# Converting the FFN weights to bf16 in a DRAM scratch while phase 1 runs

## The chip, the cores and the metric

One Trainium2 chip, all 8 cores. Each core computes one of the 8 prompt sequences and 16 of the 128 decode samples; the program is the same on all cores, with no traffic between them. The time is device microseconds of the slowest core. The five engines are named PE (matrix), DVE (vector), ACT (activation), POOL (GpSimd) and SP (which only issues DMAs here). POOL issues DMAs as well, besides its arithmetic.

## The reference, cut to what matters

One decoder layer of width 1024 over a prompt of 16 meta tokens and 4096 tokens: a mixer (sliding-window attention beside a pooling mixer), then a convolutional FFN of inner width 2816.

```python
h = rms_norm(x, g_pre_mix);  z = h @ w_in + b_in            # q, k, v, u
mix = concat(rms_norm(attn, g_attn), rms_norm(pool, g_pool)) @ w_o
x = x + rms_norm(mix, g_post_mix)
up = rms_norm(x, g_pre_ffn) @ w_up                          # w_up: [1024, 5632] float32
c = conv_b + sum over i of up[t - 2 + i] * conv_w[i]        # causal, width 3
a = gelu(c[:, :2816]) * c[:, 2816:]
x = x + rms_norm(a @ w_down, g_post_ffn)                    # w_down: [2816, 1024] float32
```

All inputs are float32. The kernel multiplies in bf16.

## The kernel before

The kernel has a setup, a phase 0 (the decode samples' mixer), a phase 1 (the prompt's mixer) and a phase 2 (the FFN of everything). Between the phases stands `P.barrier()` (lines 651 and 935): each engine waits until every other engine and every DMA issued so far is done. The phases share the on-chip memory, so the FFN weights of phase 2 have no place there while phase 1 runs.

**Order.** The order on each engine is the order in which the Python code emits instructions; each engine runs its own list strictly in order. The helpers `P.op` and `P.dma` put the waits in: before an instruction is issued, the issuing engine waits for the last writer of what it reads and for the last writer and all readers of what it writes. A DMA counts as done when it has landed. The wait stands in the issuing engine's own list, so whatever is behind it on that engine waits too. Each DMA is line 194 in the profile and each wait of an issuer line 132.

**Phase 1** runs over 33 blocks of 128 tokens, in 9 groups ("supers"): the first has one block, the eight others have four. For a super, `stage_E` does attention (pairs of units, one pair per block) with the pooling sums of `stage_C_gen` (POOL lines 732, 735, 757, 762, each followed by a DVE operation at line 750) spread between the first pairs, and the per-block normalisations of `stage_F_gen`. Then a loop over pairs of blocks (`p0`) runs `stage_G_gen` (output projection, residual; POOL's addition at line 511, then POOL's DMA `x_scratch<-x`) together with `stage_A_gen` of the next super (norm and transposes). Then `stage_B` (projections of the next super; it starts with two POOL copies, lines 694 and 695) and `stage_D` (keys and values; POOL lines 780, 790 and 793 fill `v_aug` from `kv_sb`, a ring of two), and `load_x(si + 2)`, four SP loads of 512 KB into one tile, each of which waits for the one before it. Every normalisation sends one tiny POOL operation, line 316, between two DVE operations.

**Phase 2** starts with the weight loads (lines 940 to 959). `W_up_sb` is loaded in four column groups, of 6, 6, 5 and 5 blocks of 128 columns, each by two DMAs; the two DMAs of a group write the same buffer record, so the second waits for the first. `W_dn_sb` is loaded by two DMAs in the same relation. They are issued by POOL, read float32 and write bf16. SP meanwhile issues `g_pre_ffn_bc` and `g_post_ffn_bc` and then a chain that prepares the convolution weights: 11 pieces, each two small DMAs into the one tile `ytmp` (first `conv_w`, then, waiting for it, `conv_b`), four PE transposes (line 1155) and a DVE copy into `cwb` (line 1158). Then come the norm of block 0 (`x_in<-x_scratch`, PE line 994), 11 pieces of `sconv` of one DMA each (PE line 1173, DVE line 1177), the norm of the samples, and the first matmuls with `W_up` (line 1064), which in PE's order stand behind all of this.

Of the kernel before, what the change touches and what calls it, by code (L numbers as in the profile page):

```python
# [7 lines left out]
BF16 = mybir.dt.bfloat16  # L8
# [4 lines left out]
D = 1024  # L13
NIN = 1280
DFF = 2816
NUP = 5632
NJ = 22
# [45 lines left out]
class Ring:  # L63
# [4 lines left out]
    def next(self):  # L68
        self.i = (self.i + 1) % len(self.tiles)
        return self.tiles[self.i]  # L70
# [153 lines left out]
def build_program():  # L224
    _STOPPED[0] = False
    nc = bass.Bass("TRN2", target_bir_lowering=False)
# [26 lines left out]
    w_up = din("w_up", [D, NUP])  # L253
# [18 lines left out]
    conv_sample = dout("conv_sample", [NS, 2, NUP])  # L272

    x1d = nc.dram_tensor("x1_scratch", [(NBLK + 1) * 128, D], F32, kind="Internal").ap()
    x1d_bufs = [Buf("x1d%d" % i) for i in range(NBLK + 1)]
    outb = Buf("outs")

# [11 lines left out]
def _body(P, nc, L):  # L289
    (xp, meta, xs, ck, cv, spool, sconv, w_in, b_in, sinks, w_pool, pool_scale, g_attn, g_pool, w_o, g_pre_mix,  # L290
     g_post_mix, g_pre_ffn, g_post_ffn, w_up, conv_w, conv_b, w_down, c_ident, c_bbase, c_cinv, c_sel, c_sbias,
     y_prompt, y_sample, k_prompt, v_prompt, pool_prompt, conv_prompt, k_sample, v_sample, pool_sample, conv_sample,
     x1d, x1d_bufs, outb) = [L[k] for k in (
        "xp meta xs ck cv spool sconv w_in b_in sinks w_pool pool_scale g_attn g_pool w_o g_pre_mix "
        "g_post_mix g_pre_ffn g_post_ffn w_up conv_w conv_b w_down c_ident c_bbase c_cinv c_sel c_sbias "
        "y_prompt y_sample k_prompt v_prompt pool_prompt conv_prompt k_sample v_sample pool_sample conv_sample "
        "x1d x1d_bufs outb").split()]
    if True:

        ident_f = P.sb("ident_f", [128, 128], F32)  # L300
# [19 lines left out]
        with contextlib.ExitStack() as s01:  # L320
# [95 lines left out]
            def lockstep(gens):  # L416
                gens = list(gens)
                while gens:
                    for g_ in list(gens):
                        try:  # L420
                            next(g_)
                        except StopIteration:
                            gens.remove(g_)
# [230 lines left out]
            with contextlib.ExitStack() as s1:  # L654
# [13 lines left out]
                PT_ring = P.ring("PT", [128, 4, 2, 128], BF16, 2, s1)  # L668
                den_ring = P.ring("den", [128, 8], F32, 4, s1)

                P.op("pool", lambda e: e.memset(kT2[:], 0.0), writes=[kT2])
                P.op("pool", lambda e: e.memset(uT[:], 0.0), writes=[uT])
                P.op("pool", lambda e: e.memset(v_aug[:], 0.0), writes=[v_aug])
# [123 lines left out]
                            P.dma("pool", k_prompt, kv_sb[:, 0:128], reads=[kv_sb], writes=[outb], sembuf=kv_sb)  # L797
                            P.dma("pool", v_prompt, kv_sb[:, 128:256], reads=[kv_sb], writes=[outb], sembuf=kv_sb)

                def step(gens):  # L800
                    for g_ in list(gens):
                        try:
                            next(g_)
                        except StopIteration:
                            gens.remove(g_)

                def stage_E(si, bg):
                    blocks = supers[si]
                    nb = len(blocks)
# [57 lines left out]
                    for p in range(0, len(units), 2):  # L867
                        pair = [SM_PV_gen(u) for u in (p, p + 1) if u < len(units)]
                        while pair:
                            step(pair)  # L870
                            step(fgens)
                        for u in (p + 2, p + 3):
                            if u < len(units):
                                QK(u)
                        for _ in range(4):
                            step(bg)
                        pending_F.append(p // 2)
                        if not bg:
                            for bi in pending_F:
                                fgens.append(stage_F_gen(si, bi, attn_tiles[bi], outs[bi]))  # L880
                            pending_F = []
# [34 lines left out]
                for si, blocks in enumerate(supers):  # L916
                    nb = len(blocks)
                    has_next = si + 1 < len(supers)
                    nnb = len(supers[si + 1]) if has_next else 0
                    outs = stage_E(si, [stage_C_gen(si)])  # L920
                    _stop("p1e")
                    for p0 in range(0, max(nb, nnb), 2):
                        gens = []
                        for bi in range(p0, min(p0 + 2, max(nb, nnb))):
                            if bi < nnb:
                                gens.append(stage_A_gen(si + 1, bi))
                            if bi < nb:
                                gens.append(stage_G_gen(si, bi, outs[bi]["mix"]))
                        lockstep(gens)
                    if has_next:  # L930
                        stage_B(si + 1, nb * 128)
                        stage_D(si + 1, nb)
                        if si + 2 < len(supers):
                            load_x(si + 2)
                P.barrier()
                _stop("p1")
        with contextlib.ExitStack() as s2:
# [10 lines left out]
            for q, (j0, j1) in enumerate(WUP_GROUPS):  # L948
                for j in range(j0, j1):
                    wup_of_j[j] = wup_bufs[q]  # L950
                for hv in range(2):
                    c0, c1 = hv * DFF + j0 * 128, hv * DFF + j1 * 128
                    P.dma("pool", W_up_sb[:, :, c0:c1], w_up[:, c0:c1].rearrange("(c p) n -> p c n", p=128),
                          writes=[wup_bufs[q]])
            for j0 in range(0, NJ, 11):
                P.dma("pool", W_dn_sb[:, j0:j0 + 11, :], w_down[j0 * 128:(j0 + 11) * 128, :].rearrange("(j p) n -> p j n", p=128),
                      writes=[W_dn_sb])
            P.dma("sp", g_pre_ffn_bc[:], g_pre_ffn.partition_broadcast(128), writes=[g_pre_ffn_bc])
            P.dma("sp", g_post_ffn_bc[:], g_post_ffn.partition_broadcast(128), writes=[g_post_ffn_bc])
# [333 lines left out]
```

How the kernel before makes its waits and increments, by code:

```python
    def _wait(self, e, deps):  # L124
        for key, val in deps.items():
            if key == "e:" + e.name and not (SAME_ENGINE_SYNC and e.name in ("act", "dve", "pool")):
                continue
            if key in self.dcounts:
                val = 16 * self.dcounts[key]
            if e.waited.get(key, 0) >= val:
                continue
            e.obj.wait_ge(self.sems[key], val)
            e.waited[key] = val
# [35 lines left out]
    def op(self, eng, fn, reads=(), writes=()):  # L169
        if _STOPPED[0]:
            return None
        reads = self._bufs(reads)
        writes = self._bufs(writes)
        e = self.engs[eng]
        self._wait(e, self._collect(reads, writes))
        ins = fn(e.obj)
        e.count += 1
        ins.then_inc(e.sem, 1)
        self._commit(("e:" + eng, e.count), reads, writes)
        return ins
# [1 line left out]
    def dma(self, queue, out, in_, reads=(), writes=(), sembuf=None, **kw):  # L182
        if _STOPPED[0]:
            return None
        reads = self._bufs(reads)
        writes = self._bufs(writes)
        e = self.engs[queue]
        self._wait(e, self._collect(reads, writes))
        if sembuf is None:
            sembuf = (list(writes) + list(reads))[0]
        elif isinstance(sembuf, Tile):
            sembuf = sembuf.b
        key = self._dsem(sembuf, queue)
        ins = e.obj.dma_start(out=out, in_=in_, **kw)
        ins.then_inc(self.sems[key], 16)
        self.dcounts[key] += 1
        self._commit((key, 16 * self.dcounts[key]), reads, writes)
        return ins
```

## Time and profile before

| | us |
|---|---|
| median of 2 runs (2636.39 to 2636.88) | 2636.63 |
| the profiled execution | 2641.01 |
| its slowest core, first to last instruction | 2639.4 |
| the other seven cores | 2626.1 to 2637.6 |
| phase 1, from the core's start | about 281 to 1112 |
| between the barrier and the first matmul with `W_up` | about 1112 to 1270 |

Times in the rows below are microseconds from the start of the slowest core (core 1). PE is busy 60% of the span, DVE 50%, POOL 38%, ACT 35%. No engine is near full, so it is the order of waits that sets the time in most stretches.

### The profile page before, as it was taken

How to read it: one execution, taken by the hardware profiler on the slowest of the kernel's cores; microseconds unless marked ns; L12 is line 12 of the kernel's file. 1: busy time of each engine (PE TensorE's matmuls, PEld its weight loads, DVE VectorE, ACT ScalarE, POOL GpSimd, SP SyncE). 2: the span in 40 equal slices, each digit the busy share in tenths (PEclk: the TensorE clock that was granted, in tenths of full speed). 3: DMA queues.
4: the chain of work that ended last, by engine and by line, in shares of the span. 5: the costliest groups of instructions: out<-in, count | busy, mean ns of one | idle time of the engine just before them, and what ended most of it. 6: DMA issues, size and time to landing. Idle time of an engine off the chain costs nothing.

```text
span 2639.4 us, 31377 instructions; the slowest of 8 cores (2626.1 to 2639.4 us)
## 1 busy us (share of the span) xinstructions
PE 1585.2 (60%) x8744; PEld 788.0 (30%) x8744; DVE 1328.8 (50%) x2106; ACT 917.3 (35%) x1819; POOL 1014.2 (38%) x1546
## 2 busy tenths in 40 slices
PE   0101267457556646301555879888878879788885
PEld 0000233233333333101432333333333333333332
DVE  0006343544554454301434939576675939576772
ACT  0000233333332332100432727364453727364550
POOL 0000323234324333300322818365462818365561
PEclk9855668668768767655556989999999989999997
DMA  8930111011011100297001020200202020201101
GB/s 134 119 66 1 46 36 65 17 49 64 28 38 64 44 21 35 53 147 128 34 12 36 1 96 1 71 26 25 72 1 96 1 96 1 72 25 41 56 1 49
DMA packets 55812, 129.79 MB, mean 49 GB/s; under 512 B 18573, under 2 KB 27173, under 8 KB 55255
## 3 DMA queue, kind: packets, MB, share of 16 engines
q1 hardware_dynamic: 19015, 67.73, 10.2%
q0 software_dynamic: 28368, 57.97, 9.0%
q10 hardware_dynamic: 8256, 2.10, 0.9%
q8 instruction: 71, 1.16, 0.2%
q14 instruction: 102, 0.84, 0.1%
HBM read 108.74 MB, written 38.18 MB: 56 GB/s over the span
## 4 chain that ended last, share of the span: by engine, by line
PE 34%; issue 20%; DVE 17%; DMA 12%; POOL 8%; ACT 6%; SPq 2%; another core or an unknown queue 1%; DVEq 1%; POOLq 0%; ACTq 0%
DVE ub_c L1096 7%; PE gv L1116 6%; PE ffn L1116 6%; PE gv L1064 6%; PE Q L489 5%; PE Q L699 3%; PE Q L719 2%; POOL a_sb L1103 2%; POOL stat L316 2%; POOL ub_up L1070 2%; SPq L194 2%; DMA ytmp<-conv_b 2%; DMA ytmp<-conv_w 2%; DMA W_kd<-w_in 2%; ACT ub_c L1076 2%
## 5 line engine op out<-in xcount | busy, mean ns | idle before, releaser
L1096 DVE SCALAR_TENSOR_TENSOR ub_c<-ub_up,cwb,ub_c 128x512 f32<-128x512 f32 (+1 forms) x792 | 677.5, 920 | 132.5 <-POOL halo L1082 64.7
L1064 PE MATMUL gv<-x1nT,W_up 128*128 128x512 bf16 (+1 forms) x3168 | 685.3, 377 | 56.0 <-ACT ub_c L1076 48.3
L1064 PEld LDWEIGHTS gv<-x1nT,W_up 128*128 128x128 bf16 x3168 | 304.4, 104 | 429.7 <-issue 139.6
L316 POOL TENSOR_TENSOR stat<-stat,mhalf 128x1 f32<-128x1 f32 x203 | 121.0, 603 | 721.9 <-DVE stat L314 719.5
L1076 ACT ACTIVATE ub_c<-gv,cwb 128x512 f32<-128x512 f32 (+1 forms) x396 | 273.1, 741 | 157.2 <-POOL a_sb L1103 157.1
L1103 POOL TENSOR_TENSOR a_sb<-ub_c,ub_c 128x512 bf16<-128x512 f32 (+1 forms) x198 | 281.7, 1423 | 73.4 <-ACT ub_c L1101 52.3
L1072 ACT COPY ub_up<-gv 128x512 f32<-128x512 f32 (+1 forms) x396 | 197.9, 556 | 124.0 <-PE gv L1064 123.7
L1082 POOL COPY halo<-ub_up 128x2 f32<-128x2 f32 x396 | 168.1, 425 | 160.5 <-ACT ub_up L1072 114.5
L1116 PE MATMUL gv<-W_dn,a_sb 128*128 128x512 bf16 x704 | 169.7, 404 | 74.9 <-POOL a_sb L1103 74.9
L489 PE MATMUL Q<-W_o,mixT 128*128 128x512 bf16 x544 | 161.7, 459 | 72.9 <-DVE stat L314 63.2
L1070 POOL COPY ub_up<-halo 128x2 f32<-128x2 f32 x396 | 178.3, 480 | 1.0
L1116 PE MATMUL ffn<-W_dn,a_sb 128*128 128x512 bf16 (+1 forms) x748 | 166.6, 383 | 2.8 <-POOL a_sb L1103 2.8
L984 ACT ACTIVATE xb<-x_in 128x1024 bf16<-128x1024 f32 x34 | 35.8, 1054 | 266.6 <-DMA x_in<-x_scratch 180.6
L845 ACT ACTIVATE PT<-sc_sb 128x1024 bf16<-128x1024 f32 x66 | 66.1, 1048 | 176.9 <-DVE sc_sb L840 176.9
L850 PE MATMUL Q<-v_aug,PT 128*128 128x65 bf16 x528 | 36.8, 230 | 144.2 <-ACT PT L845 136.0
L1101 ACT ACTIVATE ub_c<-ub_c 128x512 f32<-128x512 f32 (+1 forms) x198 | 117.3, 592 | 15.8 <-DVE ub_c L1096 15.8
L1116 PEld LDWEIGHTS gv<-W_dn,a_sb 128*128 128x128 bf16 x704 | 71.5, 103 | 169.8 <-issue 99.1
L495 ACT ACTIVATE x<-Q 128x512 f32<-128x512 f32 x68 | 40.6, 597 | 196.0 <-PE Q L489 81.2
L489 PEld LDWEIGHTS Q<-W_o,mixT 128*128 128x128 bf16 x544 | 59.3, 114 | 157.4 <-issue 125.2
L1116 PEld LDWEIGHTS ffn<-W_dn,a_sb 128*128 128x128 bf16 (+1 forms) x748 | 73.0, 98 | 91.4 <-issue 6.2
L788 DVE TENSOR_TENSOR kv_sb<-Q,b_in_bc 128x256 f32<-128x256 f32 x33 | 14.0, 424 | 171.1 <-PE Q L784 160.8
L511 POOL TENSOR_TENSOR x<-x,x_tm 128x1024 f32<-128x1024 f32 x33 | 76.7, 2343 | 30.6 <-DVE x L506 28.8
(172 smaller groups left out, 1818.7 us busy)
## 6 DMA issues: line engine op xcount, KB each, us to landing
x_in<-x_scratch SPq DMA_DIRECT2D x67, 512.0 KB, 3.9
x_scratch<-x POOLq DMA_DIRECT2D x34, 512.0 KB, 3.9
x_tm<-xp SPq DMA_DIRECT2D x32, 512.0 KB, 3.7
y_prompt<-ytmp POOLq DMA_DIRECT2D x32, 512.0 KB, 4.8
W_up<-w_up POOLq DMA_DIRECT2D x4, 1536.0 KB, 15.1
W_dn<-w_down POOLq DMA_DIRECT2D x2, 2816.0 KB, 22.9
W_up<-w_up POOLq DMA_DIRECT2D x4, 1280.0 KB, 14.5
Kc<-Kc SPq DMA_DIRECT2D x6, 512.0 KB, 24.9
```

The costliest lines, as they stand in the source:

```text
L316: P.op("pool", lambda e: e.tensor_tensor(out=stt[0:M, 2:3], in0=stt[0:M, 0:1], in1=mhalf_t[0:M, 0:1], op=ALU.pow), reads=[stt, mhalf_t], w ...
L489: P.op("pe", lambda e, c=c, half=half: e.matmul(out=wo[:, half * 512:(half + 1) * 512], lhsT=mixT[:, c, :], rhs=W_o_sb[:, c, half * 512:(h ...
L699: P.op("pe", lambda e, c=c: e.matmul(out=ap[:, 0:Tn], lhsT=W_in_sb[:, c, c_out * 128:(c_out + 1) * 128], rhs=xT[:, c, 0:Tn], start=(c == 0 ...
L1064: P.op("pe", lambda e, c=c, hv=hv, col=col, gv=gv: e.matmul(out=gv[:, hv, 0:N], lhsT=W_up_sb[:, c, col:col + 128], rhs=x1nT[:, c, 0:N], st ...
L1070: P.op("pool", lambda e, hv=hv, ch=ch: e.tensor_copy(out=ub.up[hv][:, 0:2], in_=halo[:, ch, :]), reads=[halo], writes=[ub.hb[hv]])
L1072: P.op("act", lambda e, hv=hv: e.copy(out=ub.up[hv][:, 2:2 + N], in_=gv[:, hv, 0:N]), reads=[gv], writes=[ub.up[hv]])
L1076: P.op("act", lambda e, hv=hv, ch=ch: e.activation(out=ub.c[hv][:, 0:N], in_=gv[:, hv, 0:N], func=AF.Identity, bias=cwb[:, ch, 3:4], scale ...
L1082: P.op("pool", lambda e, hv=hv, ch=ch: e.tensor_copy(out=halo[:, ch, :], in_=ub.up[hv][:, N:N + 2]), reads=[ub.up[hv]], writes=[halo])
L1096: P.op("dve", lambda e, hv=hv, ch=ch, i=i, in0=in0: e.scalar_tensor_tensor(out=ub.c[hv][:, 0:N], in0=in0, scalar=cwb[:, ch, i:i + 1], in1= ...
L1101: P.op("act", lambda e: e.activation(out=pub.c[0][:, 0:N], in_=pub.c[0][:, 0:N], func=AF.Gelu_apprx_tanh), writes=[pub.c[0]])
L1103: P.op("pool", lambda e: e.tensor_tensor(out=a_sb[:, pj, 0:N], in0=pub.c[0][:, 0:N], in1=pub.c[1][:, 0:N], op=ALU.mult), reads=[pub.c[0], ...
L1116: P.op("pe", lambda e, j=j, half=half: e.matmul(out=fap[0:M, half * 512:(half + 1) * 512], lhsT=a_sb[:, j, bi * 128:bi * 128 + M], rhs=W_d ...
```

## The change

Two DRAM scratch tensors are added, `wup_bf16` [1024, 5632] and `wdn_bf16` [2816, 1024]. A generator `wconv_gen`, new in phase 1, copies the weights into them in 108 chunks through a ring of two on-chip tiles of 128x704 bf16: 64 chunks of 128x704 of `w_up` and 44 of 128x512 of `w_down`. A chunk is one POOL DMA (float32 in DRAM to bf16 on chip) and one SP DMA (bf16 on chip to the scratch). A step issues the SP store of the chunk before and the POOL load of the present one. Two steps stand behind each pair of attention units in `stage_E`, behind each pass of the `p0` loop, and behind `stage_B`: 8 steps in the first super, 14 in each of the next seven; the last super has the rest. The phase-2 weight loads then read the scratch, in the same ten pieces, and are issued by SP instead of POOL. They stand in the code where they stood, ahead of SP's other loads of phase 2.

```diff
+    wup_bf = nc.dram_tensor("wup_bf16", [D, NUP], BF16, kind="Internal").ap()
+    wdn_bf = nc.dram_tensor("wdn_bf16", [DFF, D], BF16, kind="Internal").ap()
...
+                stg = P.ring("wstage", [128, 704], BF16, 2, s1)
+                wconv_buf = Buf("wconv")
+
+                def wconv_gen():
+                    chunks = []
+                    for c in range(8):
+                        for q in range(8):
+                            chunks.append((w_up[c * 128:(c + 1) * 128, q * 704:(q + 1) * 704],
+                                           wup_bf[c * 128:(c + 1) * 128, q * 704:(q + 1) * 704], 704))
+                    for r in range(NJ):
+                        for h2 in range(2):
+                            chunks.append((w_down[r * 128:(r + 1) * 128, h2 * 512:(h2 + 1) * 512],
+                                           wdn_bf[r * 128:(r + 1) * 128, h2 * 512:(h2 + 1) * 512], 512))
+                    prev = None
+                    for (src, dst, n) in chunks:
+                        if prev is not None:
+                            pt, pdst, pn = prev
+                            P.dma("sp", pdst, pt[:, 0:pn], reads=[pt], writes=[wconv_buf], sembuf=pt)
+                        t = stg.next()
+                        P.dma("pool", t[:, 0:n], src, writes=[t])
+                        prev = (t, dst, n)
+                        yield
+                    pt, pdst, pn = prev
+                    P.dma("sp", pdst, pt[:, 0:pn], reads=[pt], writes=[wconv_buf], sembuf=pt)
+                wconv = [wconv_gen()]
+
+                def wconv_steps(n):
+                    for _ in range(n):
+                        step(wconv)
...
                         for _ in range(4):
                             step(bg)
+                        wconv_steps(2)
                         pending_F.append(p // 2)
...
                         lockstep(gens)
+                        wconv_steps(2)
                     if has_next:
                         stage_B(si + 1, nb * 128)
+                        wconv_steps(2)
                         stage_D(si + 1, nb)
                         if si + 2 < len(supers):
                             load_x(si + 2)
+                while wconv:
+                    step(wconv)
                 P.barrier()
...
-                    P.dma("pool", W_up_sb[:, :, c0:c1], w_up[:, c0:c1].rearrange("(c p) n -> p c n", p=128),
+                    P.dma("sp", W_up_sb[:, :, c0:c1], wup_bf[:, c0:c1].rearrange("(c p) n -> p c n", p=128),
                           writes=[wup_bufs[q]])
             for j0 in range(0, NJ, 11):
-                P.dma("pool", W_dn_sb[:, j0:j0 + 11, :], w_down[j0 * 128:(j0 + 11) * 128, :].rearrange("(j p) n -> p j n", p=128),
+                P.dma("sp", W_dn_sb[:, j0:j0 + 11, :], wdn_bf[j0 * 128:(j0 + 11) * 128, :].rearrange("(j p) n -> p j n", p=128),
                       writes=[W_dn_sb])
```

## Rows read from the trace of the kernel before

**Rows 1.** Windows: start:end, length, busy us by engine, PE clock, DMA share, GB/s.

```profile
280.00:1108.00 828.00, 482.11 (x3232) 279.87 (x3232) 382.94 (x833) 259.15 (x504) 287.24 (x330) 0.73 0.12 41
1113.00:1242.00 129.00, 9.51 (x68) 8.25 (x68) 6.25 (x26) 1.15 (x2) 10.76 (x13) 0.50 0.91 149
```

**Rows 2.** Timeline at the barrier, POOL's issues: start, us, instruction, idle before and releaser.

```profile
1113.06 0.91 POOL L194 DMA_DIRECT2D W_up<-w_up  x1 [4.42 <-DMA x_scratch<-x]
1129.68 1.76 POOL L194 DMA_DIRECT2D W_up<-w_up  x2 [15.71 <-DMA W_up<-w_up]
...
1219.71 1.06 POOL L194 DMA_DIRECT2D W_dn<-w_down  x1 [26.54 <-DMA W_dn<-w_down]
```

**Rows 3.** Timeline at the barrier, the preparation chain up to the first matmul with W_up.

```profile
1113.44 0.37 SPq L194 DMA_DIRECT2D ytmp<-conv_w  x1
...
1220.01 0.17 DVE L1158 COPY cwb<-trf 128x16 f32<-128x16 f32 x1 [8.15 <-PE trf L1155]
...
1226.16 0.63 PE L1173 MATMUL trf<-ident_f,ytmp 32*128 32x32 f32 x4
...
1241.38 0.60 PE L1173 MATMUL trf<-ident_f,ytmp 32*128 32x32 f32 x4 [2.08 <-DMA ytmp<-sconv]
...
1244.11 0.60 PE L1173 MATMUL trf<-ident_f,ytmp 32*128 32x32 f32 x4 [2.12 <-DMA ytmp<-sconv]
...
1262.45 0.60 PE L1173 MATMUL trf<-ident_f,ytmp 32*128 32x32 f32 x4 [2.10 <-DMA ytmp<-sconv]
...
1270.12 1.91 PE L1064 MATMUL gv<-x1nT,W_up 128*128 128x128 bf16 x16
```

**Rows 4.** Chain that ended last, at the barrier: start, us, what.

```profile
1242.07 1.80 DMA ytmp<-sconv
```

**Rows 5.** DMA queues, the page, whole span: packets, MB, share of 16 engines.

```profile
q10 hardware_dynamic: 8256, 2.10, 0.9%
```

**Rows 6.** DMA queues, from 1113 to 1242.

```profile
q0 software_dynamic: 11168, 17.30, 82.9%
```

**Rows 7.** DMA queues, from 913 to 935: GB/s in 40 slices, then a queue.

```profile
GB/s 30 0 0 0 0 0 0 0 45 45 15 179 372 402 432 402 439 410 320 365 238 60 60 30 0 0 37 127 395 365 30 0 30 112 164 410 238 0 0 0
...
q1 hardware_dynamic: 576, 2.10, 31.1%
```

**Rows 8.** DMA issues, phase 1 (280 to 1108): count, KB each, median us to landing.

```profile
x_scratch<-x POOLq DMA_DIRECT2D x32, 512.0 KB, 3.8
x_tm<-meta SPq DMA_DIRECT2D x1, 64.0 KB, 2.1
```

**Rows 9.** Timeline of POOL, one super of phase 1 (895 to 1000).

```profile
901.16 1.07 POOL L316 TENSOR_TENSOR stat<-stat,mhalf 128x1 f32<-128x1 f32 x2
...
916.58 1.13 POOL L194 DMA_DIRECT2D x_scratch<-x  x2
...
928.07 0.29 POOL L790 CAST v_aug<-kv_sb 128x128 bf16<-128x128 f32 x1 [9.34 <-DVE kv_sb L788]
...
931.36 3.69 POOL L732 TENSOR_TENSOR pA<-uT 128x2108 f32<-128x2108 f32 x1
...
938.70 2.44 POOL L757 TENSOR_TENSOR pA<-pB 128x1042 f32<-128x1042 f32 x1 [0.69 <-DVE dd L750]
...
960.77 4.50 POOL L316 TENSOR_TENSOR stat<-stat,mhalf 128x1 f32<-128x1 f32 x6 [18.14 <-DVE stat L314]
```

**Rows 10.** Timeline of SP, same stretch.

```profile
916.72 13.79 SPq L194 DMA_DIRECT2D x_tm<-xp  x4
```

**Rows 11.** Chain that ended last, phase 1, in the last super.

```profile
1028.13 1.83 DMA k_prompt<-kv_sb
1031.06 3.72 POOL pA L732
```

**Rows 12.** Chain that ended last, phase 1, in the super of rows 9.

```profile
901.16 0.57 POOL stat L316
...
945.85 0.69 DVE dd L750
```

More of the change, by code:

```diff
@@ L292, in _body @@
      y_prompt, y_sample, k_prompt, v_prompt, pool_prompt, conv_prompt, k_sample, v_sample, pool_sample, conv_sample,
-     x1d, x1d_bufs, outb) = [L[k] for k in (
+     x1d, x1d_bufs, outb, wup_bf, wdn_bf) = [L[k] for k in (
         "xp meta xs ck cv spool sconv w_in b_in sinks w_pool pool_scale g_attn g_pool w_o g_pre_mix "
@@ L296, in _body @@
         "y_prompt y_sample k_prompt v_prompt pool_prompt conv_prompt k_sample v_sample pool_sample conv_sample "
-        "x1d x1d_bufs outb").split()]
+        "x1d x1d_bufs outb wup_bf wdn_bf").split()]
     if True:
@@ L669, in _body, with step @@
                 den_ring = P.ring("den", [128, 8], F32, 4, s1)
+                def step(gens):
+                    for g_ in list(gens):
+                        try:
+                            next(g_)
+                        except StopIteration:
+                            gens.remove(g_)
+                stg = P.ring("wstage", [128, 704], BF16, 2, s1)
[25 more added lines that the diff above has]
+                        step(wconv)
                 P.op("pool", lambda e: e.memset(kT2[:], 0.0), writes=[kT2])
@@ L798, in stage_D @@
                             P.dma("pool", v_prompt, kv_sb[:, 128:256], reads=[kv_sb], writes=[outb], sembuf=kv_sb)
[L800 to L805, printed above, removed]
                 def stage_E(si, bg):
```

## The prediction

> **What bounds the kernel now.** I read the windows first, to find where the engines idle together, then the timeline and the chain of waits around the barrier, then the DMA queues there, and last POOL's timeline in one super of phase 1, because the change puts work there. The windows [rows 1] show two regimes. In phase 1 the DMA engines are 12% busy and no engine is full: time goes in a chain that hops from engine to engine, often over POOL. From 1113 to 1242 PE works 9.5 us of 129 and the DMA engines are 91% busy: that is the weight load, in POOL's queue, where each group's second DMA waits for its first (15.71 us of waiting at 1129.68, 26.54 at 1219.71) [rows 2].
>
> But the load is not what the first matmul with `W_up` waits for. SP's preparation chain runs at the same time: first `conv_w` issued at 1113.44, last `cwb` copy done at 1220.2, `sconv` transposes from 1226.16 to 1262.45, first `W_up` matmul at 1270.12 [rows 3]. The load ends about 28 us earlier: its last DMA is issued at 1219.71 [rows 2] and the DMA share falls at 1242, the end of that window. The load matters only because it slows the chain: a `conv` piece takes 106.7 / 11 = 9.7 us, while an `sconv` piece with the DMA engines free takes 1244.11 - 1241.38 = 2.73 us, of it 1.80 for its DMA [rows 3, 4]. So two things can be won at the barrier: bytes and quiet. The price is an order of issue.
>
> **The change, part by part: the barrier.** *The load.* The same 11,008 rows are moved, with half the bytes read. What a packet costs is not shown for bf16 rows of 1280 to 2048 bytes, so I bound it. In the load of before the packets took 0.829 x 16 x 129 = 1711 us, 155 ns each without the completions [rows 6]. Small packets of 254 bytes took 0.009 x 16 x 2639.4 / 8256 = 46 ns [rows 5], and plain 4096-byte packets 0.311 x 16 x 22 / 512 = 214 ns [rows 7]; I take 205 for these, as the completions are in that sum. A line through the two gives 99 ns for 1536 bytes, 88 for 1280 and 120 for 2048. Each engine gets 64 packets of each `W_up` DMA and 88 of each `W_dn` DMA: 4 x 64 x 99 + 4 x 64 x 88 + 2 x 88 x 120 ns = 69 us. Upper bound, a packet costs what it did: 155 x 11,008 / 16 = 107 us. Lower bound, the best slices of a plain load, 400 GB/s and a little more [rows 7]: 17.3 MB / 0.4 = 43 us. I take 69, since both rows I drew the line through are plain copies like this one. The waits between halves stay, now in SP: of 129 us some 12 were idle [rows 1]. So the load ends 69 + 12 = 81 us after its start, and the last DMA but one lands about 10.6 us earlier, at 70.
>
> *What is queued behind it.* SP now waits inside the load, as POOL did. `g_pre_ffn_bc`, `g_post_ffn_bc` and the first `conv_w` stand behind these waits, so they can't be issued before the first `W_dn` DMA has landed, at 70 of 81 us. They then find the second `W_dn` DMA in their own queue. Behind that, and behind two loads of 128 rows of 4 KB (8 x 205 ns each = 3.3 us), `conv_w` lands at about 85 where it landed at 7. From there the chain is alone on the DMA engines. A `conv` piece has one more DMA than an `sconv` piece: 2.73 + 1.80 + about 0.25 of issue = 4.8 us. First copy at 85 + 3 = 88, ten more pieces 48: last `cwb` copy at 136 against 106.7 before, so +29. The `sconv` part took 36.3 us for ten pieces, 27.3 when undisturbed: -9. **Barrier: +20 us.** The overlap of load and chain is lost, and that costs more than the halved bytes give. With the load at 43 us instead of 69 it is -6; at 107 it is +58. If the small loads overtake the second `W_dn` DMA, it is about +10.
>
> **Phase 1, direct cost on POOL.** An issue of 128 rows takes POOL 1.13 / 2 = 0.57 us [rows 9], so a pair of steps 1.13 us and all 108 loads 61 us. Most of it falls where POOL is idle: 9.34 us ahead of line 790, 18.14 us ahead of the line 316s at 960.77 [rows 9]. It is not covered behind the first pass of the `p0` loop. There the line 316s at 901.16 start right behind the `x_scratch` issues, with no idle time, and they are on the chain [rows 9, 12]. The pair of steps goes exactly between: +1.13 plus its waits, 1.2 us, eight times.
>
> **Phase 1, the new wait.** A POOL load of chunk n+2 waits for the store of chunk n, which waits for load n. A round trip is a load and a store. A 512 KB write lands in 3.8 us and a 64 KB one in about 2.1 [rows 8]; the chunks are 352 KB read and 176 KB written, so I take 3.2 and 2.6, about 6 us a round trip. Pairs far apart don't wait. The pairs behind the second `p0` pass and behind `stage_B` do: on POOL only two copies lie between them. First load at 917.7, but behind two `x_scratch` writes of 512 KB in POOL's queue, so it lands near 922.3; its store lands at 925; then load, and the fourth load waits for the second store, at 928. POOL is free at 928.4 and has `v_aug` to copy before line 790, wanted at 928.07 [rows 9]. Lower bound: 0.6 us late. With landings a third longer, some 4 us. I take 2.0, nearer the low end, since the landings are from rows of this phase. Is POOL critical here? What is late next is `v_aug`, then `kv_sb` (a ring of two, so DVE waits), the pooling sums at 931.36, and line 750. The kernel has the experiment in it: in the last super `k_prompt` and `v_prompt` hold POOL for about 3.4 us at this place, and the sum, which otherwise starts at once [rows 9], is on the chain right behind the DMA [rows 11]. So a delay passes through in full: 2.0 us, eight times.
>
> Behind that, SP's four `x_tm` loads, 13.79 us of issue since each waits for the last [rows 10], stand in front of the next store, so POOL's second load in the first attention pair waits until about 943. Line 757 is behind it. It ran at 938.70 but its result is wanted only by DVE at 945.85 [rows 12], so this is nearly covered; I take 0.3 us a super. The loads themselves prefetch `x` two supers ahead and can be late. The remaining pairs have 18 us of idle POOL for three round trips. The traffic adds about a quarter to a DMA share of 0.12 [rows 1], and I price it at nothing, covered by the idle engines. **Phase 1: 8 x (1.2 + 2.0 + 0.3) = +28 us**, from 10 (only the direct part) to about 80.
>
> The conversion ends early in the last super (106 steps before it, 109 needed), so the barrier waits for nothing new. Phase 2 behind the first matmul is untouched.
>
> By the Trainium skill, "SBUF — State Buffer", the trap it calls DVE blocking DMA: descriptors of POOL-issued DMAs are written on chip and held up while DVE is in a two-port mode. That speaks against moving casts into phase 1; the `x_scratch` issues here show 0.57 us each beside a busy DVE, so I add nothing. If each round trip were a DVE operation longer, the sum would go towards the second rival below.
>
> **The sum.** +20 + 28 = +48 us on the profiled 2641.0, so 2689; the runs' median lies 4.4 us lower, so the forecast is 2636.6 + 48 = **2685 us**, +1.8%. About 2% (53 us) is what a measurement of this kernel can tell from no change.
>
> **The rivals.**
>
> *A, slower by more than 2%: POOL's round trips become the chain of phase 1.* All six pairs from 917.7 to the line 316s at 960.77 [rows 9] are a queue of waits; five round trips fit into 43 us if each takes less than 8.6. With `x_tm`, stores, loads and `x_scratch` in the same engines, a round trip of 10 us makes POOL 5 x 1.4 = 7 us late there and about 4 us more behind `stage_B`. Per super 1.2 + 6 + 7 = 14, in seven full supers 100 us, with the barrier 2755. For it: a 512 KB write takes 3.8 us, so 10 us is two busy landings and some. Against it: DMA engines at 12%. It decides from 8.6 us a round trip. 0.18.
>
> *B, faster than before: the load runs at the peak of a plain copy and the chain is not behind it.* This needs the small loads to be served beside the last weight DMA and the load at 43 us: conv chain from about 50, last copy at 101, `sconv` -9: the barrier gives 6 + 9 = 15 us, and only if phase 1 is covered to below that does the total fall under 2636. For it: slices of 400 GB/s exist [rows 7]. Against it: SP's wait in order, which needs no assumption, and 8 cores loading at once. With 10 to 15 us in phase 1 it ends at about 2630 to 2637. It decides from a load below some 55 us. 0.10. By the Trainium skill, "DMA: Bandwidth & Descriptors", section Bandwidth, a 16 MB load by one core reaches 425 GB/s; by that the load would take 41 us. The load of before moved 149 GB/s as bf16, 298 as read.
>
> *C, the load does not get shorter: packets, not bytes.* 107 us of packets; barrier +58, total 2637 + 58 + 28 = 2722. For it: the line's slope rests on only two rows. Against it: 46 ns for small packets. 0.10.
>
> *D, the plain case, with its own range 2650 to 2715.* 0.62.
>
> **Chances.** Of D I put two thirds below 2689 and a third above. A and C are above. B is within 2%, and faster by over 2% would need the whole chain of the barrier gone. Faster 0.03, within 2% 0.52, slower 0.45. The range reaches from 2640, just above B, to 2732, above C and below A; that leaves out most of B and most of A, 2 in 10.
>
> **What would show it.** Right: after the barrier all ten weight issues are SP's; the first `conv_w` is issued only after the first `W_dn` DMA landed, some 70 us in; `conv` pieces take 4.8 us instead of 9.7; the first line 1064 matmul comes about 178 us after the barrier instead of 158. In phase 1, POOL waits for DMAs of `wstage` and `wup_bf16` about 8 us a super behind `stage_B`, and each super grows by 3 to 4 us. Wrong: a load of 55 us or of 110 (then the barrier term is off), `conv_w` landing before the last `W_dn` DMA (the queue's order), POOL waiting where I see it idle, above all ahead of the line 316s behind the attention pairs (rival A), or the growth of a super below 1.5 us (POOL is covered after all).

## The result, and the profile after

| | before | after |
|---|---|---|
| median of the runs, us | 2638.26 | 2653.19 |
| ratio, 95% interval | | 1.0061 [1.0046, 1.0076] |
| profiled execution, us | 2641.01 | 2660.41 |
| its slowest core, us | 2639.4 | 2658.6 |
| its eight cores, mean us | 2632.2 | 2644.9 |

The change costs 0.6%, some 15 us. That is small, but its interval lies clear of 1. It is a loss, and a third of the +48 us forecast. The profiled execution of after has one core 12 us above the rest, so from here on stages are compared as means over the eight cores, in microseconds, read from each core's timeline. "Phase 1" runs from the first to the last `x_scratch` issue; "barrier" from there to the first matmul with `W_up`; "first blocks" to the first `y_prompt` issue; "rest of phase 2" to the last one. For k, l and e the means are over the cores whose granted clock was undisturbed (4, 4 and 6 of them). Below, a run is also named by its first letter (c for c_direct).

| kernel | phase 1 | barrier | first blocks | rest of phase 2 | ratio to before |
|---|---|---|---|---|---|
| before | 838.3 | 159.4 | 272.8 | 1058.9 | |
| after | 859.7 | 158.4 | 271.5 | 1055.1 | 1.0061 |
| a_conv_only | 860.1 | 161.7 | 271.4 | 1057.7 | 1.0080 |
| b_pool_loads | 857.6 | 132.5 | 271.6 | 1057.3 | 0.9966 |
| c_direct | 847.3 | 158.1 | 270.2 | 1055.5 | 1.0009 |
| d_direct_tiny | 846.6 | 159.2 | 270.5 | 1055.7 | 1.0016 |
| s_no_b_steps | 848.8 | 160.3 | 272.0 | 1055.2 | 1.0034 |
| e_direct_pool | 846.5 | 131.7 | 270.2 | 1056.2 | 0.9916 |
| h_chain_before | 838.3 | 148.1 | 272.7 | 1057.0 | 0.9960 |
| i_chain_direct_pool | 846.3 | 105.2 | 270.3 | 1056.0 | 0.9810 |
| k_split_before | 838.3 | 162.0 | 272.3 | 1055.4 | 1.0004 |
| l_split_chain_before | 837.8 | 98.3 | 272.1 | 1055.4 | 0.9775 |
| m_split_chain_direct | 846.9 | 87.2 | 270.5 | 1055.4 | 0.9726 |
| n_split_after | 860.3 | 148.4 | 271.4 | 1055.1 | none on record |

So after pays 21.4 us in phase 1, gets 1.0 back at the barrier, and 5.1 in phase 2.

**The barrier.** The timeline of after (core 7; start, us, instruction, idle before and releaser; it answers to [rows 2, 3]). A run of SP issues includes its waits.

```profile
1137.58 44.36 SPq L194 DMA_DIRECT2D W_up<-wup_bf  x8
1181.98 18.17 SPq L194 DMA_DIRECT2D W_dn<-wdn_bf  x2
1200.21 0.82 SPq L194 DMA_DIRECT2D g_pre_ffn_bc<-g_pre_ffn  x1
...
1201.90 0.37 SPq L194 DMA_DIRECT2D ytmp<-conv_w  x1
1212.49 0.24 SPq L194 DMA_DIRECT2D ytmp<-conv_b  x1
...
1214.70 0.24 SPq L194 DMA_DIRECT2D ytmp<-conv_w  x1
1216.22 0.22 SPq L194 DMA_DIRECT2D ytmp<-conv_b  x1
...
1218.39 0.24 SPq L194 DMA_DIRECT2D ytmp<-conv_w  x1
...
1251.81 0.17 DVE L1195 COPY cwb<-trf 128x16 f32<-128x16 f32 x1 [3.58 <-PE trf L1192]
...
1257.65 0.63 PE L1210 MATMUL trf<-ident_f,ytmp 32*128 32x32 f32 x4
...
1293.74 1.91 PE L1101 MATMUL gv<-x1nT,W_up 128*128 128x128 bf16 x16
```

The order is the forecast one: ten weight issues on SP, then the norm weights, then the first `conv_w`, issued 64.3 us after the first load where it was issued at once before [rows 3]. It landed at 74.9 (`conv_b`, which waits for it, is issued at 1212.49). A piece (`conv_w`, `conv_b`, transposes, copy) then takes 1218.39 - 1214.70 = 3.7 us. The last `cwb` copy comes 114.2 us after the first load, against 107.0 in before; the first `W_up` matmul at 156.2, against 157.1. Two windows of the same core (columns as in [rows 1]) and the queue over the load:

```profile
280.00:1120.00 840.00, 480.98 (x3226) 279.11 (x3227) 380.15 (x825) 257.13 (x498) 333.45 (x431) 0.73 0.33 82
1137.00:1212.00 75.00, 0.00 (x0) 0.00 (x0) 0.00 (x0) 0.00 (x0) 0.17 (x1) 0.50 0.74 245
```

```profile
q1 hardware_dynamic: 11464, 18.36, 72.3%
issues: line engine op xcount, KB each, median us to landing
W_up<-wup_bf SPq DMA_DIRECT2D x4, 1536.0 KB, 9.0
W_dn<-wdn_bf SPq DMA_DIRECT2D x2, 2816.0 KB, 14.0
W_up<-wup_bf SPq DMA_DIRECT2D x4, 1280.0 KB, 9.7
```

During the load nothing else runs in after: the overlap is gone, as forecast. The load is faster (75 us against some 129), its queue only 72% busy, since the waits between the two DMAs of each group stay.

**Phase 1.** POOL's waits in after, 280 to 1120 (engine, line, releaser: us in total, times, longest):

```profile
POOL wstage L194 <- DMA wup_bf<-wstage: 91.0, 26, 9.6
POOL wstage L194 <- DMA wdn_bf<-wstage: 44.5, 15, 8.3
```

135 us of new waits, yet phase 1 grew by 21.4, of which the issues themselves are about 9 (c_direct, below). So most of the waits must fall where POOL had been idle. The timeline of one super (core 7, answers to [rows 9, 10]) shows where one doesn't:

```profile
938.32 1.12 POOL L194 DMA_DIRECT2D wstage<-w_down  x2 [2.70 <-issue]
939.43 0.62 POOL L733 COPY kT<-kT 128x512 bf16<-128x512 bf16 x1
...
943.80 0.53 POOL L194 DMA_DIRECT2D wstage<-w_down  x1 [3.58 <-DMA wdn_bf<-wstage]
945.58 0.53 POOL L194 DMA_DIRECT2D wstage<-w_down  x1 [1.25 <-PE Q L823]
946.10 0.30 POOL L819 COPY v_aug<-v_aug 128x132 bf16<-128x132 bf16 x1
946.54 0.29 POOL L829 CAST v_aug<-kv_sb 128x128 bf16<-128x128 f32 x1
...
949.02 3.69 POOL L771 TENSOR_TENSOR pA<-uT 128x2108 f32<-128x2108 f32 x1
952.86 2.81 POOL L774 TENSOR_TENSOR pB<-pA 128x1575 f32<-128x1575 f32 x1
955.61 0.57 POOL L194 DMA_DIRECT2D wstage<-w_down  x1
964.53 0.53 POOL L194 DMA_DIRECT2D wstage<-w_down  x1 [8.35 <-DMA wdn_bf<-wstage]
965.07 1.94 POOL L796 TENSOR_TENSOR pA<-pB 128x1042 f32<-128x1042 f32 x1
```

SP in the same stretch:

```profile
947.87 12.14 SPq L194 DMA_DIRECT2D x_tm<-xp  x4
960.16 20.77 SPq L194 DMA_DIRECT2D wdn_bf<-wstage  x7
```

Behind `stage_B` POOL waits 3.58 and 1.25 us and then copies `v_aug` and casts without any further wait. Almost nothing is lost: the sum at 949.02 starts 15.4 us after PE's `W_kd` matmuls (933.58), and in before it is 931.36 - 915.95, 15.4 us too. The long wait, 8.35 us, is the second load of the first attention pair. The store it needs is the one at 960.16, and in SP's order that stands behind the four `x_tm` loads. Line 796 (757 before) is held back with it.

How much of this counts differs from super to super. On core 2, with all times from the `kT` copy that opens a super on POOL (line 757 of before is 796 in after):

| super | period before | after | c_direct | s_no_b_steps | line 757/796 before, after |
|---|---|---|---|---|---|
| 3 | 97.7 | 98.7 | 98.7 | 98.7 | 25.7, 28.7 |
| 4 | 97.2 | 99.1 | 99.1 | 99.1 | 26.8, 28.7 |
| 5 | 91.6 | 98.2 | 92.5 | 94.5 | 21.0, 28.3 |
| 6 | 97.9 | 98.6 | 98.8 | 99.1 | 25.7, 28.0 |
| 7 | 99.0 | 102.1 | 102.0 | 102.0 | 27.1, 26.5 |
| 8 | 92.4 | 93.9 | 89.4 | 90.0 | 21.0, 25.4 |

(Super 2 is the first full one. Counted from the first `x_scratch` issue it starts 9.9 us later after the change, and its period then shrinks from 107.1 to 100.2. Probably the pairs of steps in the one-block first super stand too close together; no run tests it.) With the wait, line 796 runs at 25 to 29 us in every super. In c_direct, which has no round trips, the same line runs at 26.1 to 26.6 in supers 3, 4, 6 and 7: there the 1.9 to 2.6 us more that after takes in three of them cost nothing, and the periods are the same. In supers 5 and 8 it runs at 20.2 and 17.4 in c_direct, 8 us sooner than in after, and after's period is 5.7 and 4.5 us longer. All eight cores show it: super 5 takes 98.2 to 101.8 us in after and 92.5 in c_direct, super 8 93.9 to 95.5 and 89.4.

### The profile page after: what moved, and what is told of

It reads as the page before. It is cut to its first block, busy times and chain, and to the rows that moved or that the text cites. A ratio compares the mean times of both kernels' runs of the same rounds, so it can differ in the third digit from the quotient of the medians.

```text
span 2658.6 us, 32037 instructions; the slowest of 8 cores (2639.2 to 2658.6 us)
## 1 busy us (share of the span) xinstructions
PE 1583.4 (60%) x8744; PEld 787.5 (30%) x8744; DVE 1329.4 (50%) x2106; ACT 917.6 (35%) x1819; POOL 1061.0 (40%) x1644
## 4 chain that ended last, share of the span: by engine, by line
PE 31%; issue 21%; DVE 16%; DMA 14%; POOL 8%; ACT 5%; SPq 2%; another core or an unknown queue 1%; DVEq 1%; POOLq 0%; ACTq 0%
DVE ub_c L1133 7%; PE gv L1101 6%; PE gv L1153 6%; PE ffn L1153 6%; PE Q L491 4%; POOL stat L318 2%; SPq L194 2%; POOL ub_up L1107 2%; POOL a_sb L1140 2%; PE Q L738 2%; DMA W_kd<-w_in 2%; DMA W_up<-wup_bf 2%; DMA x_tm<-xp 1%; PE Q L758 1%; ACT PT L877 1%
```

## The experiments

Edits are against after or against before, as each says. A holder of the barrier is, below, a chain of work that the first `W_up` matmul can't start before.

### Is it the order of issue or the bytes? Two halves of the change

a_conv_only is after with the ten phase-2 loads as they were before. The scratch is written and never read.

```diff
-  P.dma("sp", W_up_sb[:, :, c0:c1], wup_bf[:, c0:c1]...
+  P.dma("pool", W_up_sb[:, :, c0:c1], w_up[:, c0:c1]...     # W_dn likewise
```

> The conversion runs in phase 1 as in the changed kernel, but phase 2 loads the float32 weights from POOL's queue as the kernel before does; the scratch is written and not read. Account by stages (phase 1 +21 us a core, barrier to first W_up matmul about -1, behind it about -4): here phase 1 keeps its +21, from 838 to 859 us, and the barrier stays at 159, so about 2655 to 2660 us, ratio 1.007. Rival, the cost is not phase 1's own but came with the new loads: phase 1 near 838 and ratio 1.000. What happens to the 4 us behind the first W_up matmul is open: if they belong to the loads they vanish here.

Measured: 1.0080 [1.0058, 1.0102]; phase 1 860.1, barrier 161.7, as expected. The conversion costs 21.8 us in phase 1, as in after: the two halves of the change don't interact there.

b_pool_loads is after with the bf16 loads issued by POOL.

```diff
-  P.dma("sp", W_up_sb[:, :, c0:c1], wup_bf[:, c0:c1]...
+  P.dma("pool", W_up_sb[:, :, c0:c1], wup_bf[:, c0:c1]...   # W_dn likewise
```

> The changed kernel with one thing different: the ten bf16 loads of phase 2 are issued by POOL, so that SP's preparation chain starts at the barrier again. Theory, the order on SP ate what the halved bytes gave: the load still takes 65 to 75 us, the chain runs beside it with some 7 pieces at up to 9.7 us and the rest at 3.7, so the barrier takes 120 to 132 us instead of 158 and the total is about 2622 us, ratio 0.994. Rival, the chain is slowed by the load as long as ever and the packets cost the same: 150 us or more, ratio 1.003. Rival, something else than the order sets the barrier: 158 us, ratio 1.006.

Measured: 0.9966 [0.9949, 0.9982]; phase 1 857.6, barrier 132.5, just above the range expected. One word moves the barrier by 26 us. The chain starts at once and runs beside the load. Its queue, over the 77 us from 1135 (core 6):

```profile
q0 software_dynamic: 4000, 17.30, 65.8%
```

So the halved load gives 27 us at the barrier when the chain isn't queued behind it, and SP's order takes 26 of them away again. That is the forecast mechanism.

### Where do the 21 us of phase 1 come from?

c_direct has no round trip: each step is one cast DMA from DRAM to DRAM. The phase-2 loads are those of before; the scratch is not read.

```diff
-  P.dma("sp", pdst, pt[:, 0:pn], reads=[pt], writes=[wconv_buf], sembuf=pt)
-  t = stg.next()
-  P.dma("pool", t[:, 0:n], src, writes=[t])
+  P.dma("pool", dst, src, writes=[], sembuf=wconv_buf)
```

> As a_conv_only (float32 loads in phase 2), but each chunk is converted by one POOL DMA from DRAM to DRAM, with no on-chip tile and no SP store: the 108 issues on POOL stand where they stood, all waits for round trips are gone. Theory, waits: of the 21 us of phase 1 the direct issues cost 8 x 1.2 = 10 us and the waits 11, so phase 1 is about 848 us and the ratio 1.004. Rival, issues or traffic: phase 1 stays at 859. Rival, waits are all: 840 and ratio 1.000.

Measured: 1.0009 [0.9997, 1.0022]; phase 1 847.3, as expected, barrier 158.1. Its groups (line, engine, operation, count, busy us, mean ns, idle before), core 7:

```profile
L194 POOL DMA_DIRECT2D wup_bf<-w_up x64 | 33.6, 530 | 0.0
L194 POOL DMA_DIRECT2D wdn_bf<-w_down x44 | 23.1, 529 | 2.6 <-issue 2.6
```

The 57 us of issues cost 9.0 in phase 1. The forecast's direct term was 8 x 1.2 = 9.6. It isn't spread evenly as the forecast had it: against before, core 2 is 0.2 to 1.9 us slower in each of supers 2 to 6 and level in 7 and 8 together. The other 12.4 us of after are waits.

By the Trainium skill, "SBUF — State Buffer", the trap named DVE blocking DMA, a POOL-issued DMA stalls while DVE is in a two-port mode. The issues here show no such stall: 108 cast DMAs take POOL 530 ns each beside a DVE that is 45% busy. Whether DVE was ever in such a mode was not read.

d_direct_tiny converts 8 columns of each chunk; the rest of the scratch stays unwritten, and nothing reads it.

```diff
+  P.dma("pool", dst[:, 0:8], src[:, 0:8], writes=[], sembuf=wconv_buf)
```

> As c_direct, but each of the 108 DMAs moves only 8 of its 704 (512) columns, so the scratch stays mostly unwritten (it is not read here): the same issues, almost no traffic. If traffic costs anything in phase 1, this is below c_direct by that much; theory: the same within 3 us. Rival, traffic: phase 1 falls by 5 us or more against c_direct.

Measured: 1.0016 [1.0000, 1.0033]; phase 1 846.6. Taking away nearly all the traffic changes phase 1 by 0.7 us, less than single cores of one kernel differ (846 to 849). Traffic was rightly priced at nothing.

s_no_b_steps keeps the round trips but has no steps behind `stage_B`; the third attention pair does four instead.

```diff
-                        wconv_steps(2)
+                        wconv_steps(4 if p == 4 else 2)
...
                         stage_B(si + 1, nb * 128)
-                        wconv_steps(2)
```

> The changed kernel with the two steps behind stage_B taken away there and given to the third attention pair, so the same 14 steps a super. Theory, of the 12 us of waits in phase 1 most come from this place: POOL queues two round trips there, and the store behind the x_tm loads then holds line 796 (pA from pB) in the first attention pair. Without them phase 1 falls from 860 to 848 to 852 us, and the total to about 2643, ratio 1.003. Rival, the waits that count are in front of the normalisations behind the attention pairs: phase 1 stays at 860 or rises by 3 us a super to 880.

Measured: 1.0034 [1.0015, 1.0053]; phase 1 848.8, 10.9 us less than after and within 1.5 of c_direct. So nearly all of the waits' cost hangs on this one pair of steps. In supers 5 and 8 of core 2, line 796 runs at 21.3 and 18.6 us, close to c_direct's 20.2 and 17.4. The timeline (core 1) in the super shown above:

```profile
950.87 0.57 POOL L194 DMA_DIRECT2D wstage<-w_down  x1
954.89 0.53 POOL L194 DMA_DIRECT2D wstage<-w_down  x1 [3.46 <-DMA wdn_bf<-wstage]
955.44 1.94 POOL L796 TENSOR_TENSOR pA<-pB 128x1042 f32<-128x1042 f32 x1
```

and SP:

```profile
937.25 12.33 SPq L194 DMA_DIRECT2D x_tm<-xp  x4
949.73 24.23 SPq L194 DMA_DIRECT2D wdn_bf<-wstage  x8
```

The wait in front of line 796 is 3.46 us instead of 8.35. The harm of the pair is not where it stands but one pair later: its stores hold back the `x_tm` loads in SP's order, and these hold back the next store. Counted from the `kT` copy, `x_tm` starts at 8.4 us in after (947.87 - 939.43) and at 2.5 here (`kT` at 934.72), the store behind it at 20.7 and 15.0. That the pair is at fault is shown by this run; the way through `x_tm` is read from the timelines.

### Both together, and the chain itself

e_direct_pool is c_direct's conversion with b's loads (the two diffs above).

> Both repairs of the change together: each chunk converted by one POOL DMA from DRAM to DRAM (phase 1 of c_direct, 847 us), and the bf16 loads of phase 2 issued by POOL (barrier of b_pool_loads, 132.5 us). If the stages add, the total is 2638 + 9 - 27 = about 2618 us less 2 for what lies behind, ratio 0.991. Rival, they don't add (the scratch written by DRAM to DRAM copies is read slower, or phase 1 and the barrier share a cause): 2635 us, ratio 0.998.

Measured: 0.9916 [0.9893, 0.9939]; phase 1 846.5, barrier 131.7. Against before, phase 1 costs 8.2 and the barrier gives 27.7, where c had 9.0 and b 26.9: the parts add.

h_chain_before changes before in the preparation chain only: the pieces take turns in two tiles, and the `conv_b` row has a record of its own, so it doesn't wait for `conv_w`.

```diff
+  yp, yb = ytmp_ring.tiles[piece % 2], yb_row[piece % 2]
-  P.dma("sp", ytmp[0:3, 0:512], conv_w[:, ...], writes=[ytmp])
-  P.dma("sp", ytmp[3:4, 0:512], conv_b[:, ...], writes=[ytmp])
+  P.dma("sp", yp[0:3, 0:512], conv_w[:, ...], writes=[yp])
+  P.dma("sp", yp[3:4, 0:512], conv_b[:, ...], writes=[yb])
```

> The kernel before with no conversion and its float32 loads; only SP's preparation chain is loosened: its pieces alternate between two tiles, and conv_b does not wait for conv_w. Theory, the chain and not the load holds the first W_up matmul: with two pieces in flight 22 pieces take about 3 us each instead of 9.7 and 2.7 to 5, so the barrier falls from 159 us to 85 to 100, and the total to about 2570 to 2585 us, ratio 0.977, although no byte of the load is saved. Rival, the load is the bound: the first W_up matmul stays near the load's end at 129 us or the matmuls behind it wait for their groups until then, so no more than 30 us are won, ratio 0.989.

Measured: 0.9960 [0.9946, 0.9975]; barrier 148.1 where I expected 85 to 100: -11.3 only, although the time from the first to the last `conv_w` issue fell from 91 us to 28. The timeline (core 2) shows a holder of the barrier that I had not seen:

```profile
1139.75 0.17 DVE L1160 COPY cwb<-trf 128x16 f32<-128x16 f32 x1 [5.43 <-PE trf L1157]
...
1209.01 1.07 POOL L194 DMA_DIRECT2D W_dn<-w_down  x1 [25.40 <-DMA W_dn<-w_down]
...
1210.21 0.57 POOL L316 TENSOR_TENSOR stat<-stat,mhalf 128x1 f32<-128x1 f32 x1
1210.96 1.28 DVE L987 SCALAR_TENSOR_TENSOR xb<-x_in,stat,g_pre_ffn_bc 128x1024 bf16<-128x1024 f32 x1 [67.63 <-POOL stat L316]
...
1212.39 1.01 PE L994 MATMUL tr<-ident_b,xb 128*128 128x128 bf16 x8 [72.82 <-DVE xb L987]
```

The norm of block 0 needs one tiny POOL operation, and that stands behind the load issues and their waits. In before, POOL was free at 1220.8 [rows 2] and the last `cwb` copy came at 1220.0 [rows 3]: two holders level. The change removed one of them from POOL and put the other behind SP's load.

i_chain_direct_pool is h's chain with e.

> The loosened chain together with e_direct_pool. If the chain is the bound in both, the halved load only takes some latency off the chain's DMAs: the barrier 75 to 90 us, and phase 1 carries its +9, so the total is within 8 us of h_chain_before on either side. Rival, the load is the bound once the chain is loose: this is 20 us or more faster than h_chain_before.

Measured: 0.9810 [0.9793, 0.9827]; barrier 105.2. The rival came: this is 39 us faster than h (2590.45 against 2629.66), not within 8. On core 2 PE still waits 43.17 us for the norm of block 0 behind the last `W_dn` issue, which now comes sooner.

### The waits between the halves of the load

k_split_before is before with one record for each weight DMA, so that no load waits for another.

```diff
-  wup_bufs = [Buf("wup%d" % q) for q in ...]
+  wup_bufs = [[Buf("wup%d_%d" % (q, hv)) for hv in range(2)] for q in ...]
+  wdn_bufs = [Buf("wdn%d" % k) for k in range(2)]
```

> The kernel before with one difference: each of the ten float32 weight loads writes a buffer record of its own, so POOL issues all ten without waiting and is free after some 10 us. Theory, POOL's queue behind the load was a second holder of the barrier, almost level with SP's chain (POOL free 1220.8, last cwb copy 1220.2): alone it gives nearly nothing, 150 to 159 us at the barrier, since the chain still runs at 9.7 us a piece beside the load; ratio 0.998. Rival, the waits between the loads themselves cost: the load ends 10 to 15 us earlier and the chain with it, 145 us, ratio 0.995.

Measured: 1.0004 [0.9980, 1.0027]; barrier 162.0, 2.6 longer, just above the range expected. POOL is free soon (core 2):

```profile
1120.94 7.06 POOL L194 DMA_DIRECT2D W_up<-w_up  x8 [4.03 <-DMA x_scratch<-x]
1127.92 2.20 POOL L194 DMA_DIRECT2D W_dn<-w_down  x2
...
1237.56 0.57 POOL L316 TENSOR_TENSOR stat<-stat,mhalf 128x1 f32<-128x1 f32 x1 [107.25 <-DVE stat L314]
```

but the chain, which is serial, got slower: from the first to the last `conv_w` issue it takes 109 us instead of 91 (means of eight cores). The likely reason is that the load now has no gaps between its DMAs. One holder is removed, the other made worse.

l_split_chain_before has both, k's records and h's chain; nothing is converted.

> The kernel before with both holders taken away, and no conversion: records split, and SP's preparation chain with two pieces in flight. Theory: conv pieces some 33 us, norm of block 0 about 8, sconv 30, last norm 8: the first W_up matmul 80 to 95 us after the last x_scratch issue instead of 159, its weights are there since the first groups land by then, so the total is about 2638 - 70 = 2568 us, ratio 0.973, with float32 loads of full length. Rival, the load is the bound once both are gone: the first W_up matmul or the ones behind it wait for the load's end, 125 to 135 us, ratio 0.988.

Measured: 0.9775 [0.9726, 0.9825]; barrier 98.3, a little over the 80 to 95 expected. Singly the two edits give -11.3 and +2.6 at the barrier, together -61.1.

m_split_chain_direct is l with e's conversion and bf16 loads.

> As l_split_chain_before, with the conversion by DRAM to DRAM copies in phase 1 and bf16 loads from POOL. Theory, with both holders gone the load is off the path, so halving it buys little: barrier 75 to 88 us, and phase 1 costs its 8.5 us, so this is 0 to 8 us slower than l_split_chain_before. Rival, the load still slows every small DMA of the chain: 10 us or more faster at the barrier, and this one is the fastest kernel, ratio 0.970.

Measured: 0.9726 [0.9699, 0.9753], median 2571.97; barrier 87.2, phase 1 846.9. It has the lowest ratio of the study. The windows of l and m during the load (core 5 of each):

```profile
1106.00:1180.00 74.00, 11.91 (x84) 10.23 (x85) 10.10 (x46) 1.15 (x2) 9.98 (x13) 0.50 1.10 184
```

```profile
1122.00:1180.00 58.00, 8.29 (x60) 7.23 (x60) 5.49 (x22) 1.15 (x2) 9.66 (x12) 0.50 1.00 317
```

The bf16 load is moved at 317 GB/s against 184; these count bytes written, and the float32 load reads twice as many. At the barrier this is worth 98.3 - 87.2 = 11.1 us, so the load still slowed the chain, as the rival had it; that m would be 0 to 8 us slower than l did not come. The conversion costs 846.9 - 837.8 = 9.1 in phase 1. The four stages of m sum to 3.6 us less than those of l, and the intervals of the two overlap: whether converting is worth anything once the barrier is mended is not settled by these runs.

n_split_after is after with k's records.

> The changed kernel with the records of the ten weight loads split, so that SP issues them without waiting and reaches its first conv_w some 10 us into the barrier instead of 63. It tells SP's wait apart from the order in the queue. Theory of the forecast, queue order: the small loads stand behind the ten weight loads in SP's queue and land no earlier than the last one, at about 65 us, so the barrier is 145 to 158 us and the ratio 1.002 to 1.006. Rival, only the wait in order held them: conv_w lands within 20 us, the barrier is 125 to 135 us as in b_pool_loads and the ratio 0.997.

Measured: no ratio on record; barrier 148.4, as expected, 10.0 less than after. `conv_w` was not issued soon after the loads, though no SP wait stands between them (core 2):

```profile
1129.01 30.02 SPq L194 DMA_DIRECT2D W_up<-wup_bf  x8
1159.08 10.95 SPq L194 DMA_DIRECT2D W_dn<-wdn_bf  x2
1170.07 8.81 SPq L194 DMA_DIRECT2D g_pre_ffn_bc<-g_pre_ffn  x1
1178.93 1.94 SPq L194 DMA_DIRECT2D g_post_ffn_bc<-g_post_ffn  x1
1180.91 0.63 SPq L194 DMA_DIRECT2D ytmp<-conv_w  x1
1193.04 0.24 SPq L194 DMA_DIRECT2D ytmp<-conv_b  x1
```

The issues themselves take 3.8 us each (30.02 / 8) where POOL's take 0.9 (7.06 / 8 in k). My reading is that SP's queue holds the issuer back while it is full; no view shows how full it is. `conv_w` lands 64 us in. So the chain stands behind the load for two reasons, SP's waits and SP's queue; taking the waits away alone gives back 10 of the 26 us.

## Why the prediction was wrong, point by point

**The barrier: +20 forecast, -1.0 measured: right in mechanism, wrong in two sizes.** "SP now waits inside the load" held, and so did what is queued behind it; b against after prices that order at 26 us. The stretch behind the last `cwb` copy, 178 - 136 = 42 us, was 42.0. The 22 us between forecast and measurement lie ahead of it:

- *The load and what follows in its queue*: `conv_w` was to land at 85 us, it landed at 74.9. The failed step is the line through two packet rows, 99 ns for 1536 bytes; the packets of after took 78 ns each (0.723 x 16 x 77 us / 11464). By bytes read, these loads run at about one rate. In bytes read per ns of one DMA engine's packet time: before 2 x 17.30 MB / 1711 us = 20.2; after 18.36 MB / (0.723 x 16 x 77 us) = 20.6; b 17.30 MB / (0.658 x 16 x 77 us) = 21.3, with packets of 4.3 KB instead of 1.6. In k and l, where nothing waits between the DMAs and the queue's share reads 109% and 100%, it is 18.6 and 19.1. The 20.2 could be had from [rows 6] by doubling the bytes for the float32 source, and the 4096-byte packets at 205 ns in my own working give 20.0. Two rows agreed on 20 bytes per ns, and instead I ran a line to a 254-byte packet. With 20.2 the load's packets take 17.3 MB / (16 x 20.2) = 54 us, not 69. Against that, the waits between halves left more idle than the 12 us I took: 28% of 77 us is 21. I had taken the 12 from the share of all queues [rows 1], which the chain's DMAs help to fill; the load's own queue was idle 17.1% of 129 us, 22 us, in before as well [rows 6].
- *The piece*: 4.8 us forecast, 3.7 measured, ten times. I had taken 1.80 us, the landing of a 32-row `sconv` DMA [rows 4], for each small DMA. From the issue of a 3-row `conv_w` to that of the `conv_b` released by it, 1216.22 - 1214.70, it is 1.5.

**What I missed in before.** I wrote that the load matters only because it slows the chain. It also held POOL, and with it the norm of block 0, to within 1 us of the same moment (h). Moving the issue to SP removed that holder; the chain alone sets the barrier of after, so the forecast would not have moved by it, but the value of every other edit at the barrier hangs on it.

**Phase 1: +28 forecast, +21.4 measured.** The direct part, 9.6, was right in total (c: 9.0), but not in its place: c is not slower by the same amount in every super. The waits, 18.4 forecast, cost 12.4, and not where I put them. "A delay passes through in full: 2.0 us" failed: the first cast of `v_aug` came 1.46 us behind DVE's first `kv_sb` (945.08) where it was 0.62 before, and the sum behind it was not late at all. "Nearly covered; I take 0.3 us a super" failed the other way: the load behind `x_tm` held line 796 back to 25 to 29 us; against c that cost nothing in four supers, and 5.7 and 4.5 us in the two fast ones. I had read only one super, and took its slack for that of all. The two errors partly cancelled. That the cost came through line 796 rests on the timelines; that it came from the pair behind `stage_B` is shown by s.

**Behind the first matmul: 0 forecast, -5.1 measured.** k, which converts nothing, shows the same 1055.4 where before shows 1058.9. In h, which converts nothing either, four cores take 1055.0 to 1055.7 and four 1058.3 to 1059.1. So about 4 us there don't come from the conversion. What they come from is open.

**The rivals.** A (round trips over 8.6 us) did not come: a load lands in 3.6 us and a store in 1.9, 5.5 a round trip against the 6 I took. B did not come as told, since the chain was behind the load; its other half, the load without the order, is b, and gave 27 us at the barrier where B had 15. C fell: the time went by bytes. The traffic, priced at nothing, cost no more than 0.7 us (c against d).

Summed by stage, +21.4 - 1.0 - 5.1 is +15.3, against 14.9 us between the medians. I had forecast +48: 21 of the 33 us too much are the barrier's, 7 are phase 1's, 5 phase 2's.

## What to carry to other kernels

Before a load is made smaller, look at what shares the issuer's queue with it: here one word, which engine issues, was worth 26 us, as much as halving the bytes. Ask for every long idle stretch which waits end level, since removing one of two gave 11 us or nothing and removing both gave 61. Price a load of packets like these by the bytes it reads, and read the slack of a moved step in several rounds of a loop, not one.

## What the hardware showed that I had not expected

- **Bytes read set the load time, not packets**, from 1.6 to 4.3 KB a packet, cast or plain: 20.2 to 21.3 bytes per ns and engine in before, after and b. With the DMA engines full that was 317 GB/s in m and, counting reads, (2 x 11.30 + 2.33) MB / 74 us = 337 GB/s in l (in the window above, 11.30 MB written by the load and 2.33 MB of the rest), while all eight cores load. The Trainium skill, "DMA: Bandwidth & Descriptors", section Bandwidth, gives 425 GB/s for a 16 MB load of one core and about 358 for each when both cores of a pair stream; these runs lie under the second figure.
- **SP's issue takes longer behind undrained loads**: in n 3.8 us for one of 1.3 to 1.5 MB and 8.8 for one of 512 KB, against 0.8 for the latter in after, where SP had waited. POOL's issues of the weight loads took 0.9 (k) and didn't grow.
- **A small DMA on another queue pays for a bulk load beside it**: in l the `sconv` DMAs of 64 KB take 6 to 7 us from issue to the transposes that wait for them, instead of the 1.8 of [rows 4].
- **A cast DMA from DRAM to DRAM** of 128 rows of 704 costs POOL 0.53 us and landed in 4.7 us; it needed no on-chip tile and no second queue, and saved the 12 us of waits.
- **A stall that comes once**: on every core of after and c_direct POOL stands 2.6 to 2.7 us in "issue" before one pair of these DMAs, behind two `x_scratch` writes at the end of super 7; d, with almost no traffic, has it as well, before doesn't. It makes the `kT` copy late and goes with a period of super 7 of 102 in after, c and s (97 to 99 in before), and a shorter super 8 in c. Its cause is open.
